# Attention of a streaming trunk: order of own queries, values and scores on TensorE, and which weight buffers load first

### What does this kernel compute?

```python
q = (rms_norm(h, attn_norm) @ w_q)          # 16 heads of 64
k, v = split(rms_norm(h, kv_norm) @ w_kv)   # 4 KV heads of 64
s = q @ k.T * 64 ** -0.5 + alibi_bias
m = max(max(s), sink)
p = exp(s - m); p = p / (sum(p) + exp(sink - m))
h = h + (p @ v) @ w_o
h = h + conv_ffn(rms_norm(h, ffn_norm), w_up, conv_w, w_down)
```

### What does the change do?

The copy of the own queries no longer waits for the past rows' product: a semaphore `q_own_full` releases it, and the product that makes the scale columns stands ahead of the past rows' product. The query transposes are split into own and past ones. The values are multiplied in four parts between transposes and scores, the residual rows come after the third scores, and VectorE scales the values after the second softmax instead of before it. The buffers `spl_bigs` are taken in the order 0, 2, 1, 3, and the first two of them are loaded once the keys are done (`S_KV + 2`) instead of once the values are done (`S_END`). Elsewhere two single-use semaphores of VectorE become its common chain.

```diff
-    big += [*raw_bigs, raw1_bigs[0], *act_bigs, raw1_bigs[1], *spl_bigs]
+    big += [*raw_bigs, raw1_bigs[0], *act_bigs, raw1_bigs[1], *spl_bigs[0::2], *spl_bigs[1::2]]
...
                 if n == EARLY + 8:
+                    sp.wait_ge(slab_used, S_KV + 2)
+                if n == EARLY + 10:
                     sp.wait_ge(slab_used, S_END)
...
-            eng.wait_ge(big_used, B_O)
+            eng.wait_ge(q_own_full, 1)
             eng.wait_ge(col_read, 1)
             run(qtok[:, :], ps[:, 6, :], ACT.Copy, scale=rq[0]).then_inc(q_copied, 1)
...
-                packed_own(o1, xq, k, two_k(n, k), 512, k == 0, k == KD - 1)
-            for k in range(KD):
-                n = B_Q + k // 2
-                ins = packed_past(o1_past, xq, k, two_k(n, k), 512, k == 0, k == KD - 1)
-                if k % 2 == 1:
-                    ins.then_inc(big_used, 1)
+                ins = packed_own(o1, xq, k, two_k(n, k), 512, k == 0, k == KD - 1)
+            ins.then_inc(q_own_full, 1)
...
             ins.then_inc(col_full, 1)
...
+            for k in range(KD):
+                n = B_Q + k // 2
+                ins = packed_past(o1_past, xq, k, two_k(n, k), 512, k == 0, k == KD - 1)
+                if k % 2 == 1:
+                    ins.then_inc(big_used, 1)
+
+            def values(k0, k1):
+
+                for k in range(k0, k1):
+                    s, i = S_KV + 2 + k // (KD // 2), k % (KD // 2)
+                    if i == 0:
+                        pe.wait_ge(hi_done, s + 1)
+                        lo_wait(pe, s)
...
+            def own_transposes():
                 pe.wait_ge(q_copied, 1)
+                pe.wait_ge(kt_done, 2)
+                for n in range(4):
+                    ins = tr(ps[:, 4, n * P:(n + 1) * P], qtok[:, n * P:(n + 1) * P], ident)
+                ins.then_inc(qt_full, 1)
+
+            def past_transposes():
                 pe.wait_ge(past_scaled, 1)
-                pe.wait_ge(kt_done, 2)
-                turned(4, qtok, 5, qpast, 4).then_inc(qt_full, 1)
+                for i in range(2):
+                    ins = tr(ps[:, 5, i * P:(i + 1) * P], qpast[:, i * P:(i + 1) * P], ident)
+                ins.then_inc(qt_past_full, 1)
...
-            values(0)
-            query_transposes()
+            own_transposes()
+            values(0, 1)
+            past_transposes()
+            values(1, 2)
+            scores(0)
+            values(2, 4)
+            scores(1)
+            values(4, KD)
+            scores(2)
             residual_rows()
-            scores(0)
-            values(1)
-            scores(1)
-            scores(2)
             transposes(0)
             product(0)
             scores(3)
...
             dve.wait_ge(col_read, 2)
+            dve.wait_ge(big_used, B_O)
             ts(qpast[:, :], o1_past, rq[1], None, ALU.mult).then_inc(past_scaled, 1)
-            dve.wait_ge(qt_full, 1)
+            dve.wait_ge(qt_past_full, 1)
...
             soft(0)
+            soft(1)
             values_scaled()
-            soft(1)
             normalise(0)
```

More of the change, by code:

```diff
@@ L340, in trunk @@
         low_out, gate_sum, value_sum, dn_half = sem("low_out"), sem("gate_sum"), sem("value_sum"), sem("dn_half")
-        glu_sig, glu_mul, glu_done, sq0_done, xn_done, xu_hi, xu_lo, stat0_full, stat0_read, rinv0 = (
-            sem(n) for n in ("glu_sig", "glu_mul", "glu_done", "sq0_done", "xn_done", "xu_hi", "xu_lo", "stat0_full",
-                             "stat0_read", "rinv0"))
+        glu_sig, glu_done, sq0_done, xn_done, xu_hi, xu_lo, stat0_full, stat0_read = (
+            sem(n) for n in ("glu_sig", "glu_done", "sq0_done", "xn_done", "xu_hi", "xu_lo", "stat0_full", "stat0_read"))
         tap_done, tap1_added, conv_done, silu_done, act_done, act_hi, act_lo = (
@@ L348, in trunk @@
                                        "rinv1", "kt_done", "col_full", "col_read", "v_done"))
+        q_own_full, qt_past_full = sem("q_own_full"), sem("qt_past_full")
         q_copied, qt_full, qt_copied, score_full, score_done, negm_ready, exp_done, p_ready = (
@@ L1118, in values @@
                         ins = mm(o, xkv[:, k, 0, a:b], lo, start=False, stop=k == KD - 1 and n == 0)
-                ins.then_inc(slab_used, 1)
-            def query_transposes():
+                    if i == KD // 2 - 1:
+                        ins.then_inc(slab_used, 1)
+            def own_transposes():
                 pe.wait_ge(q_copied, 1)
+                pe.wait_ge(kt_done, 2)
[3 more added lines that the diff above has]
+            def past_transposes():
                 pe.wait_ge(past_scaled, 1)
-                pe.wait_ge(kt_done, 2)
-                turned(4, qtok, 5, qpast, 4).then_inc(qt_full, 1)
+                for i in range(2):
+                    ins = tr(ps[:, 5, i * P:(i + 1) * P], qpast[:, i * P:(i + 1) * P], ident)
+                ins.then_inc(qt_past_full, 1)
             def scores(quad):
@@ L1479, in gated @@
                 dve.wait_ge(value_sum, m + 1)
-                tt(vsum[m % 2][:, :], vsum[m % 2][:, :], gsum[m % 2][:, :], ALU.mult).then_inc(glu_mul, 1)
-                dve.wait_ge(glu_mul, m + 1)
+                link(tt(vsum[m % 2][:, :], vsum[m % 2][:, :], gsum[m % 2][:, :], ALU.mult))
                 pr = vsum[m % 2][:, :].rearrange("p (t c) -> p t c", t=T)
@@ L1503, in _ @@
             dve.wait_ge(stat0_read, 1)
-            nc.vector.reciprocal(rinv[:, :], rinv[:, :]).then_inc(rinv0, 1)
-            dve.wait_ge(rinv0, 1)
+            link(nc.vector.reciprocal(rinv[:, :], rinv[:, :]))
             def normal(k):
```

### Where does the old version spend its time?

How to read it: one execution, slowest core, us unless ns; L and a number is a source line. 1 busy time by engine, 2 the same in 40 slices (tenths; PEclk the granted TensorE clock), 3 DMA queues, 4 the chain that set the end, 5 groups by cost and what they waited for, 6 DMA issues and landing times.

```text
span 465.9 us, 10478 instructions; the slowest of 8 cores (461.0 to 465.9 us)
## 1 busy us (share of the span) xinstructions
PE 415.1 (89%) x4209; PEld 328.8 (71%) x4209; DVE 319.9 (69%) x699; ACT 244.3 (52%) x480; POOL 23.6 (5%) x25
## 2 busy tenths in 40 slices
PE   0825787999998799999999999999988989999995
PEld 0614676879997799999999999999464434444531
DVE  6997987778886799999999967665057213333421
ACT  2495322268666488788878756554036124333320
POOL 2002252300000000000000000000000000000000
PEclk9975998999999799999999999999995999999999
DMA  8900574447996169899897788767919999999300
GB/s 225 334 34 1 99 120 78 86 78 217 312 331 181 46 191 312 247 288 264 260 315 235 245 256 282 216 225 245 312 34 300 331 352 310 321 340 338 139 0 24
DMA packets 30684, 99.32 MB, mean 213 GB/s; under 512 B 3563, under 2 KB 13101, under 8 KB 25261
## 3 DMA queue, kind: packets, MB, share of 16 engines
q1 hardware_dynamic: 29117, 96.07, 68.3%
q10 hardware_dynamic: 1520, 2.58, 1.7%
HBM read 97.40 MB, written 1.25 MB: 212 GB/s over the span
## 4 chain that ended last, share of the span: by engine, by line
PE 85%; ACT 6%; DVE 6%; issue 2%; DMA 1%; ACTq 0%
PE ps L992 29%; PE ps L993 14%; PE ps L1060 12%; PE ps L1068 6%; PE ps L903 4%; PE ps L1256 4%; PE ps L890 3%; PE ps L945 2%; PE ps L917 1%; ACT win L623 1%; PE ps L1075 1%; PE ps L939 1%; PE ps L1031 1%; PE ps L1145 1%; PE ps L1157 1%
## 5 line engine op out<-in xcount | busy, mean ns | idle before, releaser
L1464 DVE TENSOR_TENSOR w_lo<-raw,w_hi 128x1024 fp32r<-128x1024 f32 (+1 forms) x88 | 105.2, 1198 | 24.5 <-ACT w_hi L666 24.1
L992 PE MATMUL ps<-xu,w_hi 128*128 128x424 f32 x352 | 109.7, 376 | 3.4 <-DVE xu L1513 3.4
L666 ACT ACTIVATE w_hi<-raw 128x1024 fp32r<-128x1024 f32 (+1 forms) x88 | 90.9, 1036 | 28.1 <-PE ps L993 27.0
L993 PE MATMUL ps<-xu,w_lo 128*128 128x212 f32 x352 | 92.5, 263 | 0.0
L992 PEld LDWEIGHTS ps<-xu,w_hi 128*128 128x128 f32 x352 | 67.6, 192 | 5.5 <-issue 3.7
L993 PEld LDWEIGHTS ps<-xu,w_lo 128*128 128x128 f32 x352 | 68.5, 195 | 0.0
L992 PE MATMUL ps<-act,w_hi 128*128 128x420 f32 x176 | 53.2, 368 | 0.0
L993 PE MATMUL ps<-act,w_lo 128*128 128x210 f32 x176 | 45.5, 259 | 0.0
L992 PE MATMUL ps<-xg,w_hi 128*128 128x432 f32 x128 | 39.6, 372 | 0.0
L993 PE MATMUL ps<-xg,w_lo 128*128 128x216 f32 x128 | 33.6, 263 | 0.0
L993 PEld LDWEIGHTS ps<-act,w_lo 128*128 128x128 f32 x176 | 33.6, 191 | 0.0
(11 more groups left out here) (314 smaller groups left out, 690.3 us busy)
## 6 DMA issues: line engine op xcount, KB each, us to landing
raw<-w_up SPq DMA_DIRECT2D x44, 512.0 KB, 5.9
raw<-w_glu SPq DMA_DIRECT2D x16, 512.0 KB, 11.4
raw<-w_dn SPq DMA_DIRECT2D x16, 448.0 KB, 4.9
big_act<-w_up SPq DMA_DIRECT2D x7, 1024.0 KB, 12.6
big<-w_up SPq DMA_DIRECT2D x6, 1024.0 KB, 19.1
big_raw<-w_up SPq DMA_DIRECT2D x5, 1024.0 KB, 14.7
big<-w_dn SPq DMA_DIRECT2D x5, 1024.0 KB, 15.4
toep<-kern_scratch SPq DMA_DIRECT2D x64, 64.0 KB, 3.3
```

The lines of the kernel that those rows point to most:

```text
L666: run(w_hi[:, s % NSPL, 0:n], raw_of(s), ACT.Copy).then_inc(hi_done, 1)
L992: mm(acc_of(a, 2 * n), hi, x[:, k, :, :].rearrange("p e n -> p (e n)"), start=start, stop=False)
L993: return mm(acc_of(a, n), lo, x[:, k, 0, 0:n], start=False, stop=stop)
L1464: tt(w_lo[:, s % NSPL, n], raw_of(s)[:, n], f32(w_hi[:, s % NSPL, n]), ALU.subtract).then_inc(lo_done, 1)
```

### How fast was the old version?

| | before |
|---|---|
| median of the timed runs | 468.64 us |
| the profiled execution, its own time | 467.73 us |
| its span, from first to last instruction of the slowest core | 465.9 us |
| spans of the eight cores | 461.0 to 465.9 us |
| TensorE busy | 415.1 us, 89% of the span |
| VectorE busy | 319.9 us, 69% |
| ScalarE busy | 244.3 us, 52% |
| chain that ended last | TensorE 85%, ScalarE 6%, VectorE 6%, issue 2%, DMA 1% |

### Faster or slower?

Change in run time: -1.4%.

The changed kernel takes 0.9855 of the time before, 95% interval 0.984 to 0.9871: 468.64 us becomes 0.9855 x 468.64 = 461.8 us, 6.8 us less. The interval reaches from 6.0 to 7.5 us.

A forecast was written before the change was run, and what follows sets the result against it. TensorE was taken to end last, held up only where VectorE's softmax is slower. Idle time of 3.2 us plus clock terms of 0.7 and 1.7 us made 5.6 us saved: 463.2 us, range 461.0 to 466.8 us.

The forecast's parts named there:

- Two idle times of TensorE, 1.41 and 1.77 us, go, worth 3.2 us: TensorE's idle 1.41 us ahead of the third scores and 1.77 us ahead of the first transposes goes: 3.2 us.
- The clock stays up: Behind the idle times, the upper clock level saves 0.7 us of fourth scores and 1.7 us of first output projection.
- It hides the copy of the own queries behind the past rows' product, so the first scores start some 3 us earlier: Copy hidden behind the past rows' product of 3.59 us; first scores and VectorE's chain start some 3 us earlier.
- The two early buffers bring nothing: 2 MB of weights start loading about 20 us earlier; alone no gain, only loads kept ahead of an earlier TensorE.
- The probabilities are ready about when the residual rows end: First quad's scaled probabilities ready about when the moved residual rows end, although scaling of the values still stands ahead.
- The way to a slower kernel: Clock falls anyway and stays low over the three later projections, some 1.7 us or more on each: about 470 us.

### Why the forecast held, and which of its steps did not

The main cause of the 6.8 us is the order of the work on TensorE. Multiplying most of the values, and the residual rows, behind the first scores instead of ahead of them starts VectorE's softmax earlier and gives TensorE something to do while it runs. With this order alone, the queries and buffers left as they were, the kernel took 0.9876 of the time before (0.985 to 0.9903), and the attention stage, from the query product to the last product with the values, shrank from 44.27 to 38.68 us. The whole change brought it to 38.12 us.

- **Two idle times of TensorE, 1.41 and 1.77 us, go, worth 3.2 us: right.** Both are gone in the trace after. With the idle times filled with useless transposes, so that only the clock changed, the stage took 41.38 us; with the whole change, at the same full clock, it took 38.12 us. The 3.26 us between them are the two idle times, 3.18 us, and a wait that is 0.08 us shorter. The new order alone reaches 2.7 of them (38.68 us); the rest came only with the earlier queries.
- **The clock stays up: right, and its term was too small.** The forecast had 2.4 us, 0.7 for the fourth scores and 1.7 for the first output projection. The low clock also covered the first and second transposes (1.14 us each instead of 0.70) and the first product with the values (1.20 instead of 0.74). That makes some 3.8 us. A wait for VectorE ahead of the second transposes, which the forecast had not counted, takes some of it back: it is 0.79 us in the kernel after and 0.87 us with the idle times filled. At half clock TensorE came there late enough not to wait. Filling the idle times, with nothing else changed, measured 2.9 us in the stage and 0.9946 (0.9913 to 0.9979) in the time.
- **"It hides the copy of the own queries behind the past rows' product, so the first scores start some 3 us earlier": the failed step.** The start did come 3.0 us earlier (13.7 us into the stage instead of 16.7), but not for this reason. With the own queries alone copied and turned earlier, and the old order kept, the first scores start at 16.7 us as before, the idle times of 1.41 and 1.77 us are back, and the kernel takes 0.9989 (0.9962 to 1.0017). In the old order the copy was hidden anyway, behind half of the values: it ended at 337.72 us, and its transposes started at 339.54 us without a wait. What kept the first scores back was that half of the values and the residual rows, TensorE work of 2.8 and 1.6 us ahead of them. They had to move. With them moved, the earlier queries are worth 38.68 - 38.12 = 0.56 us; 0.19 us of that was a wait of TensorE for the copy, and the other 0.37 us is not assigned. The forecast time survived this wrong step because the change held the new order too, and because the sum counted the idle times and not the earlier start. For the earlier queries alone the same reasoning would have forecast a gain where there was none.
- **The two early buffers bring nothing: right.** Without them the stage takes the same 38.12 us, no product waits for a load, and the time is 0.9874 of before (0.9845 to 0.9902).
- **The probabilities are ready about when the residual rows end: right.** In the trace after VectorE ends the first quad's scaling at 347.63 us and TensorE starts the transposes at 347.76 us without a wait.
- **The way to a slower kernel, a clock that stays low through the later projections, did not come about.** It is 1.00 in every part of the stage on all eight cores.

So the time of 461.8 us lies in the forecast range of 461.0 to 466.8 us, 1.4 us under the forecast of 463.2. The terms in the stage: 2.9 us of clock against 2.4 in the sum, 3.26 us of idle time against 3.2, and 0.0 of buffers, 6.15 us in all against 5.6. The last 0.65 us of the timed 6.8 are not explained; they are less than the width of its interval (6.0 to 7.5 us).

The Trainium skill bears on this in "TensorE: Matmul & The Clock Gate", Part 1, "HAM oscillation": waits between stretches of matmuls bring the clock down, and what follows them pays for it. Its example has waits for DMA that are longer than those here. The traces agree in kind: with the idle times of 1.41 and 1.77 us, the granted clock was 0.50, the lower of TensorE's two levels (1.2 GHz), from 350 to 356 us on core 1; without them it was 1.00. The same page says in Part 4 that transposes do not count as activity of the engine in the same way, and by that alone the kernel whose idle times were filled with transposes should have lost its clock too. It did not: 11 and 14 transposes, 1.42 and 1.75 us long, kept it at 1.00. Here the measurement decides, for such short stretches with other matmuls between them; longer ones were not tried.

### What carries over to other kernels?

When TensorE waits for a softmax, look at what stands ahead of the first scores that they don't need, and move it behind them: the same work is then the filler. An idle time has to be priced with what the clock does behind it; here 3.2 us of idle time cost 2.9 us more in slow matmuls, and filling it with useless work showed that price by itself. A wait can be hidden by a slow engine ahead of it and appear once the engine is fast, as the one of 0.79 us did. An operation made ready earlier gains nothing while its consumer stands behind other work in its own queue.

### What was not expected of the hardware?

Idle time of 1.41 and 1.77 us, with scores of 0.93 us between them, was enough here to bring the clock to its lower level. When it falls differs by core. The granted clock, by the view of busy time by stage in the kernel before, core 1 and then core 6 (PEclk is the third figure from the end):

```profile
346.00:350.00 4.00, 1.63 (x16) 0.85 (x12) 3.83 (x12) 2.24 (x12) 0.00 (x0) 0.98 0.44 145
350.00:353.00 3.00, 1.44 (x14) 1.21 (x16) 2.93 (x7) 2.13 (x10) 0.00 (x0) 0.50 1.04 322
353.00:356.00 3.00, 3.00 (x29) 2.05 (x27) 2.23 (x8) 2.02 (x9) 0.00 (x0) 0.50 1.04 268
356.00:360.50 4.50, 4.50 (x22) 1.40 (x24) 3.39 (x9) 2.68 (x11) 0.00 (x0) 0.55 0.92 297
```

```profile
346.00:350.00 4.00, 2.84 (x28) 2.38 (x30) 3.83 (x11) 2.77 (x13) 0.00 (x0) 0.50 1.05 403
350.00:353.00 3.00, 3.00 (x18) 1.52 (x16) 2.29 (x7) 1.64 (x7) 0.00 (x0) 0.50 1.01 289
353.00:356.00 3.00, 3.00 (x16) 0.77 (x16) 2.01 (x6) 2.02 (x9) 0.00 (x0) 0.61 0.99 276
356.00:360.50 4.50, 4.50 (x60) 2.17 (x52) 1.56 (x4) 0.67 (x2) 0.00 (x0) 1.00 0.95 299
```

All eight cores lost it before, none after. With the clock held up in the kernel after, the stage takes the same time on all eight cores within 0.05 us; with the fall it spreads from 41.95 to 44.56 us.
